# Forget gates with tokens on the partitions, the residual stores behind the first expert's splits, and fewer filler products, in a two-layer decoder kernel

## The edit

1. The forget logits are computed tile by tile with the tokens on the output's partitions (`narrow`): the features are the stationary operand, and the gate weights' high and low parts, side by side, the moving one of 32 columns. That is 64 products instead of 24 products of 512 columns. Bias, log-sigmoid and the subtraction run on 128 x 64 elements instead of 16 x 512. The running sum over tokens is made by ten f32 products with a triangular and an all-one matrix, two units later on TensorE, and ScalarE copies it out of PSUM after the second half of V. The bias is loaded spread over all partitions.
2. The three residual stores of the layer norm move behind the first splits of the experts, where all four are now issued together, in both layers.
3. At the entry to the experts, 11 instead of 18 filler products, in both layers.

```diff
-        fbias = sb("fbias", [H_B, 1])
+        fbias = sb("fbias", [P, H_B])
...
-        f_log, f_tmp = at(3072, S)[0:H_B, :], at(3584, S)[0:H_B, :]
+        f_log, f_tmp = rmin, rinv
...
+            def narrow(t, w):
+
+                n = 2 * w.shape[3]
+                for k in range(K):
+                    for m, part in enumerate(hT_block(k, slice(t * P, (t + 1) * P))):
+                        mm = pe.matmul(ps[:, 6, t * n:(t + 1) * n], part,
+                                       w[:, k, :, :].rearrange("p a n -> p (a n)"),
+                                       start=k == 0 and m == 0, stop=k == K - 1 and m == 1)
+                return mm
...
                     entry_table(e, slice(0, 2), ps[:, IDS_BANKS[e], 0:2]).then_inc(ids_done, 1)
-                    idle_products(3, 4)
+                    idle_products(2, 4)
                 pe.wait_ge(rt_ready, L + 1)
                 for e in range(3):
                     entry_table(e, slice(2, 4), ps[:, 6, 2 * e:2 * e + 2]).then_inc(tbl_done, 1)
-                    idle_products(2, 4)
-                idle_products(3, 4)
+                idle_products(5, 4)
...
-            for k in range(K):
-                mm = products(ps[0:H_B, 6, :], (gkf[:, k, 0, :], gkf[:, k, 1, :]), hT_block(k, slice(0, S)), k)
+            for t in range(T):
+                mm = narrow(t, gkf)
             mm.then_inc(fl_done, 1)
             for u in range(U_FOX + T, U_PAIRS):
                 unit(u, frees=1 if u == U_PAIRS - 1 else 0)
+                if u == U_FOX + T + 1:
+                    pe.wait_ge(f_ready, 1)
+                    for t in range(T):
+                        for s in range(t + 1):
+                            mm = pe.matmul(ps[0:H_B, VALUE, t * P:(t + 1) * P], f_log[:, s * H_B:(s + 1) * H_B],
+                                           upto[:, :] if s == t else one[:, :].to_broadcast([P, P]),
+                                           start=s == 0, stop=s == t)
+                    mm.then_inc(cum_done, 1)
...
-                act.dma_start(fbias[:, :], forget_bias.rearrange("(e a) -> e a", a=1)
+                act.dma_start(fbias[:, :], forget_bias.rearrange("(a e) -> a e", a=1).to_broadcast([P, H_B])
...
             def scale_residual(L, t):
                 act.wait_ge(ln_ready, 2 * L * T + t + 1)
                 act.mul(dealt(H[:, t, :], K), blocks(Hp[:, t, :], K), ALPHA).then_inc(h_scaled, 1)
-                if t < T - 1:
-                    begin_sums(L, t)
-
-            def begin_sums(L, t):
-                act.wait_ge(h_scaled, T * L + t + 1)
-                act.dma_start(sum_rows[t * P:(t + 1) * P, :], H[:, t, :]).then_inc(sums_begun, 16)
...
                 high_half(L, 4)
                 high_half(L, 5)
-                begin_sums(L, T - 1)
+                for t in range(T):
+                    act.wait_ge(h_scaled, T * L + t + 1)
+                    act.dma_start(sum_rows[t * P:(t + 1) * P, :], H[:, t, :]).then_inc(sums_begun, 16)
...
+                if p == 1:
+                    act.wait_ge(cum_done, 1)
+                    act.copy(cumT[0:H_B, :], ps[0:H_B, VALUE, :]).then_inc(cum_ev, 1)
                 split(fox0 + 2 + p)
...
-                    do(dve.tensor_scalar(f_tmp, ps[0:H_B, 6, :], fbias[:, 0:1], None, ALU.add))
+                    f3 = f_tmp.rearrange("p (t h) -> p t h", t=T)
+                    halves = ps[:, 6, 0:2 * T * H_B].rearrange("p (t a h) -> p t a h", t=T, a=2)
+                    do(dve.tensor_tensor(f3, halves[:, :, 1, :], fbias[:, :].unsqueeze(1).to_broadcast([P, T, H_B]), ALU.add))
+                    do(dve.tensor_tensor(f3, halves[:, :, 0, :], f3, ALU.add))
                     dve.tensor_scalar(f_log, f_tmp, 0.0, None, ALU.min).then_inc(fl_z, 1)
                     dve.wait_ge(fl_ln, 1)
-                    dve.wait_ge(fl_z, 1)
-                    dve.tensor_tensor_scan(cumT[0:H_B, :], f_log, f_tmp, 0.0, ALU.add, ALU.subtract).then_inc(cum_ev, 1)
+                    dve.tensor_tensor(f_log, f_log, f_tmp, ALU.subtract).then_inc(f_ready, 1)
```

More of the change, by code:

```diff
@@ L319, in yoco_trunk @@
         sums_loaded = [sem(f"sums_loaded{n}") for n in range(T)]
-        fl_done, fl_z, fl_ln, cum_ev, cum_stored = (
-            sem(n) for n in ("fl_done", "fl_z", "fl_ln", "cum_ev", "cum_stored"))
+        fl_done, fl_z, fl_ln, f_ready, cum_done, cum_ev, cum_stored = (
+            sem(n) for n in ("fl_done", "fl_z", "fl_ln", "f_ready", "cum_done", "cum_ev", "cum_stored"))
         cum_put = [sem("cum_put0"), sem("cum_put1")]
```

## The program it belongs to

```python
def fox_shared_kv(h, kv_w, forget_bias):
    proj = h @ kv_w
    k, v, fl = jnp.split(proj, [FD, 2 * FD], axis=-1)          # fl: 512 tokens x 16 heads
    ...
    log_f = jax.nn.log_sigmoid(fl.astype(jnp.float32) + forget_bias.astype(jnp.float32))
    cum = jnp.cumsum(log_f, axis=1)                            # over the tokens

def grouped_moe(x, router_w, router_bias, w_gate, w_up, w_down):
    ...                                                        # gates: two experts of one group for each token
    h = jax.nn.silu(jnp.einsum('td,edf->tef', xt, w_gate)) * jnp.einsum('td,edf->tef', xt, w_up)
    h = h * gates[..., None].astype(h.dtype)
    y = jnp.einsum('tef,efd->td', h, w_down)

# in each layer, twice:  h = layer_norm(ALPHA * h + mix, ...);  h = layer_norm(ALPHA * h + ffn, ...)
```

## Baseline

| | |
|---|---|
| time, median of 3 runs | 1221.16 us (1220.42 to 1222.24) |
| time of the profiled execution | 1221.16 us |
| span of the profiled execution | 1219.5 us |
| TensorE (PE) busy | 1187.0 us, 97% |
| VectorE (DVE) busy | 894.8 us, 73% |
| ScalarE (ACT) busy | 703.2 us, 58% |
| moved by DMA | 281.51 MB, mean 231 GB/s |
| mean granted TensorE clock | 0.997 |

### Profiler output for the unedited kernel

How to read it: one execution, slowest core, us unless ns; L and a number is a source line. 1 busy time by engine, 2 the same in 40 slices (tenths; PEclk the granted TensorE clock), 3 DMA queues, 4 the chain that set the end, 5 groups by cost and what they waited for, 6 DMA issues and landing times.

```text
span 1219.5 us, 14897 instructions
## 1 busy us (share of the span) xinstructions
PE 1187.0 (97%) x5756; PEld 937.5 (77%) x5757; DVE 894.8 (73%) x1158; ACT 703.2 (58%) x865; POOL 183.7 (15%) x158
## 2 busy tenths in 40 slices
PE   8999999999999999999999999999999999999995
PEld 5787588877888888876777776678878888888873
DVE  5275545668999988989544555675669999899886
ACT  4432524256777776865433453664257768678672
POOL 1000000210231221210000000000212222122111
PEclk9999999999999999999999999999999999999998
DMA  8223031279999999998130420322389999999973
GB/s 288 72 78 130 1 104 70 87 257 359 350 371 377 367 373 377 363 369 299 69 105 18 156 87 21 125 80 87 140 308 333 372 367 374 376 372 372 370 272 138
DMA packets 66234, 281.51 MB, mean 231 GB/s; under 512 B 12742, under 2 KB 12998, under 8 KB 41586
## 3 DMA queue, kind: packets, MB, share of 16 engines
q1 hardware_dynamic: 49248, 247.55, 53.1%
q0 software_dynamic: 12288, 28.42, 8.1%
q10 hardware_dynamic: 4626, 4.57, 1.1%
HBM read 270.98 MB, written 25.20 MB: 243 GB/s over the span
## 4 chain that ended last, share of the span: by engine, by line
PE 84%; DVE 6%; DMA 5%; issue 2%; ACT 1%; POOL 0%; DVEq 0%; SPq 0%; ACTq 0%
PE ps L717 23%; PE ps L719 22%; PE ps L718 22%; DMA ring<-in_moe_w_up_dram 3%; PE ps L1151 2%; PE ps L875 2%; PE ps L1161 2%; DVE ring_r L1597 2%; PE ps L1174 2%; DMA ring<-in_moe_w_down_dram 1%; PE ps L884 1%; DMA ring<-in_kv_w_dram 1%; PE ps L787 1%; PE ps L812 1%; PE ps L711 1%
## 5 line engine op out<-in xcount | busy, mean ns | idle before, releaser
L1597 DVE TENSOR_TENSOR ring_r<-ring,ring_r 128x2048 fp32r<-128x2048 f32 x128 | 292.0, 2286 | 7.9 <-ACT ring_r L1335 7.8
L1335 ACT CAST ring_r<-ring 128x2048 fp32r<-128x2048 f32 x128 | 241.5, 1927 | 7.5 <-DMA ring<-in_moe_w_gate_dram 5.9
L718 PE MATMUL ps<-ring_r,xgT_r 128*128 128x512 f32 x528 | 205.9, 390 | 0.0
L1335 ACT CAST high_r<-ring 128x2048 fp32r<-128x2048 f32 x64 | 122.0, 1915 | 103.0 <-DMA ring<-in_moe_w_up_dram 101.5
L1597 DVE TENSOR_TENSOR ring_r<-ring,high_r 128x2048 fp32r<-128x2048 f32 x64 | 145.9, 2292 | 32.0 <-ACT high_r L1335 31.5
L613 POOL DMA_INDIRECT sum_rows<-arena,tokv x28 | 57.9, 2067 | 387.7 <-ACT arena L1386 387.7
L718 PEld LDWEIGHTS ps<-ring_r,xgT_r 128*128 128x128 f32 x528 | 99.4, 188 | 18.6
L717 PE MATMUL ps<-ring_r,xgT_r 128*128 128x512 f32 x272 | 108.9, 400 | 0.0
L719 PE MATMUL ps<-ring_r,xgT_r 128*128 128x512 f32 x272 | 106.0, 390 | 0.0
L717 PE MATMUL ps<-high_r,xgT_r 128*128 128x512 f32 x256 | 102.7, 401 | 1.6 <-DVE xgT_r L1811 1.4
L717 PE MATMUL ps<-featT,ring_r 128*128 128x512 f32 x256 | 103.8, 405 | 0.0
(11 more groups left out here) (278 smaller groups left out, 2099.8 us busy)
## 6 DMA issues: line engine op xcount, KB each, us to landing
ring<-in_moe_w_gate_dram SPq DMA_DIRECT2D x64, 1024.0 KB, 10.7
ring<-in_moe_w_up_dram SPq DMA_DIRECT2D x64, 1024.0 KB, 11.7
ring<-in_moe_w_down_dram SPq DMA_DIRECT2D x64, 1024.0 KB, 11.4
ring<-in_gla_w_in_dram SPq DMA_DIRECT2D x6, 2048.0 KB, 9.9
ring<-in_kv_w_dram SPq DMA_DIRECT2D x4, 2048.0 KB, 12.9
ring<-in_fox_w_qg_dram SPq DMA_DIRECT2D x4, 2048.0 KB, 8.0
ring<-in_gla_w_out_dram SPq DMA_DIRECT2D x2, 2048.0 KB, 7.8
h_rows<-arena POOLq DMA_DIRECT2D x8, 512.0 KB, 2.9
```

What stands on the lines that cost most here:

```text
L718: pe.matmul(o, left[0], right[1], start=False, stop=False)
L1335: act.copy(high, w).then_inc(half_high, 1)
L1597: dve.tensor_tensor(low, w, high.bitcast(F32), ALU.subtract).then_inc(half_low, 1)
```

## Measured

Change in run time: +0.84%.

| | before | after |
|---|---|---|
| time, median of 5 runs | 1221.37 us (1220.42 to 1223.45) | 1230.32 us (1229.45 to 1236.86) |
| ratio, 95% interval | | 1.0084 (1.0062 to 1.0105) |
| span of the profiled execution | 1219.5 us | 1228.8 us |
| TensorE busy | 1187.0 us | 1193.8 us |
| mean granted TensorE clock | 0.997 | 0.992 |

The account below looks back on a forecast made before the run. DMA was taken to limit the expert stages' end, TensorE the stretch between the layers; twice +2.4 us a layer (+4.8) and +1.2 us gave about +6 us, 1227 us, range 1221 to 1231.5.

Parts of the forecast that it names:

- the two expert stages: Expert stages of both layers: stores 4.2 us, less 1 absorbed, less 0.8 from fewer fillers, +2.4 us a layer, twice +4.8.
- the forget path: Between the layers, where TensorE sets the pace: narrow products and running sum against 24 logit products, +1.2 us.
- the narrow products: Forget logits on TensorE: 64 narrow products cost 5.4 us, perhaps 6.5, against 5.5 us for the 24 before.
- The price at full clock: Each narrow product in the forget path takes 0.085 us, as with a full stationary tile and few columns.
- The running sum: Forget path on TensorE: ten products at 0.23 us each cost at most 2.3 us; 1.2 us was taken.
- The stores: Expert stage's full DMA stream: three residual stores take 4.2 us a layer, of which 1 us is absorbed in gaps.
- time to landing: Expert-stage loads: it grows from 9.0 to 15.9 us, a backlog, so early additions are paid at the layer's end.
- The fillers: Entry to the experts: seven fewer, 1.9 us a layer of TensorE, counted as 0.8 us earlier because of a gather.
- the shorter chain on VectorE and ScalarE: Forget path between the layers: the chain was not waited for, so shortening it was given no gain.
- the running sum that comes later: Forget path: the later sum still arrives before the first scores need it, so no wait was counted.

## Afterwards

### Why the prediction had the direction and missed the parts

It forecast 1227 us, +5.8 us, by +4.8 us in the two expert stages and +1.2 us in the forget path. The kernel took 1230.32 us, ratio 1.0084, with the parts the other way round: **the main cause is the forget path on TensorE, which alone made the kernel slower by a ratio of 1.0076 (1.0056 to 1.0096), +9.3 us.** From 592 us to the first scores TensorE waits for 0.8 us in all, before and after, so each microsecond added to it there is a microsecond of the total. In the profile of the changed kernel the stretch from the first layer's experts to the first scores is 7.44 us longer: 3.3 us by a granted clock that fell to half, 2.5 us by the running sum and 1.6 us by the narrow products even at full clock.

| part of the 7.44 us | forecast | measured | from |
|---|---|---|---|
| 64 narrow products at full clock instead of 24 wide ones | -0.1 to +1 | +1.6 | 64 x 0.111 = 7.1 us against 5.5 us |
| half clock inside the narrow products | none | +1.7 | 8.82 us against 7.1 us |
| half clock in the unit of wide products for V behind them | none | +1.6 | first seven at 0.43 to 0.61 us instead of 0.23 us |
| running sum on TensorE | +1.2 | +2.5 | 2.30 us, and 0.43 us instead of 0.23 us behind it |

- **The step that failed first: the narrow products were priced by their number and their columns alone, at the full clock.** From 602 to 611 us TensorE is 100% busy in the records and runs nothing but full stationary tiles with 32 moving columns; meanwhile its granted clock falls from 1.00 to 0.50, so from 2.4 to 1.2 GHz, and stays there to about 614 us. The fall costs 1.7 + 1.6 = 3.3 us. It is shown by undoing that alone: with the 64 products in four groups of 16, each behind a unit of wide products, the granted clock stayed at 1.00, the products took 6.87 us and the kernel 1226.99 us, 3.3 us less. The Trainium skill ("TensorE: Matmul & The Clock Gate", Part 1) says that "the default state is throttled, and activity releases the throttle"; the trace agrees so far as the clock rose to 1.00 again at about 614 us, when wide products had run, and it adds that a TensorE which the records show as fully busy can still be throttled.
- **The price at full clock came from the wrong row.** It took 0.085 us from products of two columns with a rounded f32 tile. With 32 columns they start 0.111 us apart in the timeline, as long as the clock is at 1.00. At that price the 64 products cost 7.1 us and not 5.4 us, more than the 5.5 us of the 24 wide products that they replace.
- **The running sum was halved without a reason.** Its bound was 0.23 us for each of ten products, 2.3 us, and 1.2 us was taken. Each of its f32 products, which are not rounded, stands in the trace as two instructions, and the twenty take 2.30 us. The bound was the price, but by luck: it came from rounded products of 512 columns, which stand as one instruction each. In the trace of the kernel before, the router's 8 unrounded products for a row tile already stand as 16 instructions.
- **The stores: the failed step is that only 1 us of their 4.2 us a layer would be absorbed.** With the stores alone moved, the ratio was 1.0002 (0.9990 to 1.0013), where 3.2 us a layer was forecast. The DMA share rose from 0.92 to 1.01 at 282 to 300 us and from 0.98 to 1.00 at 300 to 400 us, about 3.6 us of gaps that were filled. The reading that time to landing grows over the stage (9.0 to 15.9 us before) was right; it was taken to mean that the stream had only 1 us of gaps left from the start, while the early part of the stage, where landing takes 9 us, still has them. One execution with the stores alone moved, of 1224.67 us, was 3.0 us longer in the second expert stage all the same; whether the stores did that stays open.
- **The fillers: 0.8 us a layer was counted as kept, and the times show no gain.** With the fillers alone cut, the ratio was 1.0013 (0.9998 to 1.0028). TensorE comes to the first expert earlier and then waits for gathered rows, 0.8 us at the first entry; it turned the second expert's rows 0.88 us earlier there, of which 0.25 us were left behind the stage. At the second entry of that run it waited 2.4 us for the rows, the granted clock fell to 0.54, and 10 of 12 executions had a mean clock of 0.995 or less, against 3 of 25 of the kernel before.
- **What held:** slower was forecast with 0.74; the shorter chain on VectorE and ScalarE gained nothing, and the running sum that comes later is not waited for by the first scores (0.8 us of waiting for ScalarE's copy of Q stands there before and after).

The three parts alone add to 0.76 + 0.02 + 0.13 = 0.91%, the whole is 0.84% (0.62 to 1.05). In the profile the forget path's stretch was forecast 6.2 us too short (1.2 against 7.44 us) and the expert stages 2.9 us too long (4.8 against 1.9 us), so it is by luck that the sum came nearer to the time than its parts. The forget path alone measured more than the 7.44 us of that one profile; in its own profile the clock fell sooner, which made the same stretch 9.1 us longer, and it fell once more at the entry to the second layer's experts. What stays open is which entries to the experts lose the clock: it fell at the second entry in the profiles of the changed kernel (0.53 at 906 to 908 us), of the forget path alone and of the fillers alone, and not in that of the kernel with the narrow products in four groups, which has as few fillers as the changed one. Only with the fillers alone cut had TensorE waited for more than 0.2 us at a time before the fall.

### What to carry to other kernels

Where TensorE sets the pace, price a small-output product by a row of the same kind of operands and as many columns, count an unrounded f32 product as the two instructions that it stands as, and look at how many narrow products stand in a row: spread between wide products the same 64 cost 3.3 us less. Moving a sum from a VectorE that nothing waits for onto a TensorE that hardly ever waits costs its whole length, even if the chain of dependent steps gets shorter. Before a transfer is called paid in full, add up the gaps of the stream from the place where it is put in to the place where the backlog first stalls an engine.

### What the runs showed of the hardware

- The granted clock can fall to 0.50 with no idle time on TensorE in the records: during 64 products in a row of 128 x 128 stationary and 32 moving columns it fell at 607.5 us in one execution and at about 605 us in another, and in four groups of 16 between wide products it stayed at 1.00. The mean granted clock of the changed kernel's 22 executions ran from 0.985 to 0.993, with times of 1229.0 to 1237.5 us; with the four groups it was 0.995 to 0.997 in six.
- After the fall the wide products themselves ran at 0.43 instead of 0.23 us until about 614 us.
- A product of f32 operands of 128 columns that are not rounded stands as two instructions of 0.115 us each; a rounded one with 32 columns stands as one, and at full clock these start 0.111 us apart.
